# Layer-2 mixers: the output product of a token tile moved wholly into the second half of one tile, with the emptying of its bank and the row's sum moved forward

## The chip, the cores and the metric

The kernel runs on one core of a Trainium2 chip. The metric is the device time of one execution in microseconds. Before the change it is 2322.76 us, the median of three runs (2322.7 to 2325.72).

The core has a matmul engine (TensorE, PE in the profile; its weight loads are PEld), a vector engine (VectorE, DVE), a scalar engine (ScalarE, ACT), a general engine (GpSimd, POOL) and SyncE (SP), which here issues the transfers. Each runs its own list of instructions in order; semaphores hold an engine until another has finished a step.

## The reference, cut to what matters

Two layers on 1024 tokens of width 1024, in float32. The first layer mixes tokens by pooling, a convolution and a stick-breaking attention. The second, which the change touches, normalizes, projects into three mixers (a state-space mixer, windowed attention, a gated delta rule), joins their outputs into one row of 1024, multiplies it by `w_out` (the output product), normalizes the product, adds it to the residual (the row's sum), and then runs a feed-forward network. The change moves work of the two lines that compute `mix` and the first new `x`:

```python
proj = h @ w_in[l]
(a_q, a_k, a_v, s_z, s_xbc, s_dt, g_qkv, g_z, g_b, g_a) = jnp.split(proj, offs, axis=-1)
att = swa_sink_alibi(a_q, a_k, a_v, attn_sinks[l])
ssd = ssd_mixer(s_z, s_xbc, s_dt, ...)
gdn = gdn_mixer(g_qkv, g_z, g_b, g_a, ...)
mix = jnp.concatenate([att, ssd, gdn], axis=-1) @ w_out[l]
x = x + rmsnorm(mix, post_mix_norm[l])
h = rmsnorm(x, pre_ffn_norm[l])
f = (jax.nn.silu(h @ ffn_w_gate[l]) * (h @ ffn_w_up[l])) @ ffn_w_down[l]
x = x + rmsnorm(f, post_ffn_norm[l])
```

Inside the delta rule every chunk needs a triangular solve; the kernel builds the inverse by doubling, in steps of size 2, 4, 8, 16, 32 and 64.

## The kernel before

`layer2_mixers` (L2131) works on eight tiles of 128 tokens. It is a pipeline of three stages: the function `tile(n, i, t)`, which each engine has for itself, handles at once the *front* of tile n (turning the features, scores, attention, state-space mixer), the *chain* of tile i = n-1 (the triangular inverse, the delta rule) and the *output product* of tile t = n-2. `tiles` (L2226) calls it for n = 0 to 9; a number outside 0 to 7 becomes None. So tiles n = 2 to 7 have a front, a chain and a product at once; the call (None, 7, 6) has a chain and a product but no front; tile 7's own product is done by `last_chunks`.

The order on each engine is written out by hand. On TensorE one call goes through the chain's steps T2, X2, T4, X4, T8, X8, T16, X16, T32, X32, T64, X64, wt, vn, o, each a set of small matmuls that waits for a copy by ScalarE (the T copies) or a subtraction by VectorE (V) of the step before. Between them stand pieces of the front: transposes of the features (L2891), score products, transposes of the exponentials (L3111), attention, state products.

The output product is 48 matmuls of 128x512 (`output`, L2904, all recorded under the helper's line L124): two halves of 512 columns, each 8 chunks by 3 passes (high and low parts of both operands). Both halves of a tile use the same accumulator bank 7. Hence matmul 24 waits for `pc0`, ScalarE's copy of the first half out of the bank (`moved(t, 0)`, L2397), and matmul 0 of the next tile waits for `pc1`, the copy of the second half. `fill(name)` places a slice of the 48 at a named point; the table FILL (L3241) says which. Before the change the slices 0 to 32 stand from X16 to the end of the call in which the tile is t, and the slices 32 to 48, named in OWN, stand in the next call, at x2, t4, x4 and t16. FILL_END is the table of the call without a front.

Behind the product: ScalarE's copies `moved`, squares and sums (`squared`), VectorE's mean, ScalarE's root, VectorE's `scaled` (L2647, writes RAW), GpSimd's sum `x2` (L2361, adds RAW to the residual X), SyncE's write of X to memory, ScalarE's squares of X (`squared_sum`, L2422). `moved(t, 0)` writes RAW and so waits for the sum of tile t-1. On GpSimd the sum stands behind `vbt` (L2356), which waits for the chain's vn. On ScalarE `moved(t, 0)` stands behind the copy of vn, and ahead of the squares of o (L2574) that begin the delta rule's output normalization.

Of the kernel before, what the change touches and what calls it, by code (L numbers as in the profile page):

```python
# [16 lines left out]
ALU = mybir.AluOpType  # L17
# [1508 lines left out]
SH, GH, AH = 8, 4, 4  # L1526
# [604 lines left out]
def layer2_mixers(nc, block, C, W, small, feats, acs_rows, D2, room_at, h_at, h_hi, h_lo, w_out, bias_in, x_in, g_post, g_pre, x_out, U0, PS, G):  # L2131
# [4 lines left out]
    with ExitStack() as ctx:  # L2136
# [60 lines left out]
        LAST = NT - 1  # L2197
# [33 lines left out]
        def earlier(t):  # L2231

            return t - 1 if t is not None and t else None
# [66 lines left out]
        @block.gpsimd  # L2300
        def _(g):
            poolF.open(g)
            poolG.open(g)
            poolP.open(g)
            g.memset(KP[:], 0.0).then_inc(z_init, 1)
            g.memset(VP[:], 0.0).then_inc(z_init, 1)
            g.memset(zero[:], 0.0).then_inc(z_init, 1)
            g.memset(VT[:], 0.0).then_inc(z_init, 1)
            g.memset(VA[:], 0.0).then_inc(z_init, 1)
            g.wait_ge(c_here, 16)  # L2310
            g.wait_ge(z_init, 9)

            def tile(n, i, t):
                if i is not None:

                    vectF.wait(g, "kb", i)
                    tensG.wait_last(g, "wt", i)
                    poolG.done("kbg", g.tensor_tensor(heads(KBG[:], GH), heads(KB[:], GH), per(PT[:, PEA + SH:PEA + NH], GH, 64), ALU.mult))
                    if i:
                        tensD.wait_last(g, "ds", i)  # L2320
                    poolG.done("kd", g.tensor_tensor(heads(KD[:], GH), heads(NQK[:, 256:], GH), per(PT[:, PED + SH:PED + NH], GH, 64), ALU.mult))
                    vectD.wait_last(g, "s3", i)
                    poolG.done("pes", copy(g, PSC[:], PT[:, PES:PES + 2], zero))
                    scalF.wait(g, "ga", i)
                    vectG.wait_last(g, "ogz", i)
                    poolG.done("gzn", g.tensor_tensor(heads(GZN[:], GH), heads(GA[:, 0:256], GH), over(row("gdn_norm", 64), GH), ALU.mult))
                    scalF.wait(g, "qt", i)
                    tensG.wait_last(g, "o", i)
                    poolG.done("qgt", copy(g, QGT[:], QT[:, 2:4, :], zero))
                    vectF.wait(g, "qkd", i)  # L2330
                    poolG.done("qkdc", copy(g, QKDC[:], QKD[:], zero))
                if n is not None:
                    vectF.wait_last(g, "st1", n)
                    poolG.wait_last(g, "pes", n)
                    poolF.done("par", g.tensor_copy(PT[:], prm[:, n, :]))
                    g.wait_ge(f_here, 16 * n + 16)
                    tensF.wait_last(g, "yo", n)
                    poolF.done("keep0", copy(g, BC[:], F[:, B0:B0 + 4, :], zero))
                    poolF.wait_last(g, "kprev", n)
                    g.wait_ge(f_late, LATE)  # L2340
                    poolF.done("keep1", copy(g, AQK[:], F[:, AQ0:AQ0 + 3, :], zero))
                if n is not None:
                    scalF.wait(g, "xs", n)
                    vectF.wait_last(g, "yx", n)
                    poolF.done("xd", g.tensor_tensor(heads(XD[:], SH), heads(XS[:], SH), per(row("dskip", SH), SH, 64), ALU.mult))
                if n is not None:
                    tensF.wait(g, "swas", n)
                    poolF.wait(g, "keep1", n)
                    poolF.done("kprev", copy(g, KP[:], AQK[:, 2, :], zero))
                if n is not None:  # L2350
                    vectF.wait(g, "nc3", n)
                    tensG.wait_last(g, "T16", n)
                    poolF.done("nm", g.tensor_tensor(NM[:], NTRC[:].unsqueeze(1).to_broadcast([P, 4, GH, 32]),
                                                     NMASK.unsqueeze(2).to_broadcast([P, 4, GH, 32]), ALU.mult))
                    tensG.wait_last(g, "vn", n)
                    poolF.done("vbt", g.tensor_tensor(heads(VBT[:], GH), heads(VB[:, 0:256], GH), per(PT[:, PBE:PBE + GH], GH, 64), ALU.mult))  # L2356
                prod = earlier(t) if t != LAST else None
                if prod is not None:
                    vectP.wait(g, "scaled", prod)
                    g.wait_ge(x_here, 16 * (prod + 1))  # L2360
                    poolP.done("x2", g.tensor_tensor(X[:], X[:], RAW[:], ALU.add))  # L2361
                if n is not None:
                    tensF.wait(g, "att", n)
                    poolF.done("vprev", copy(g, VP[:], GA[:, 256:384], zero))
                if n is None and i is not None:
                    tensF.wait(g, "stn", LAST)
                    W.split_lo(g, U0)
                    W.split_lo(g, U0 + 1)
                    vectP.wait(g, "scaled", t)
                    g.wait_ge(x_here, 16 * (t + 1))  # L2370
                    poolP.done("x2", g.tensor_tensor(X[:], X[:], RAW[:], ALU.add))

            tiles(tile)
            vectP.wait(g, "scaled", LAST)
            g.wait_ge(x7_here, 16)
            g.tensor_tensor(X7, X7, RAW[:], ALU.add).then_inc(x7_done, 1)

        @block.scalar
        def _(a):
# [12 lines left out]
            def moved(t, hf, src):  # L2392

                tensP.wait(a, f"p{hf}", t)
                if hf == 0 and t:
                    poolP.wait(a, "x2", t - 1)
                scalP.done(f"pc{hf}", a.copy(RAW[:, cols(hf)], src))  # L2397
# [39 lines left out]
            def tile(n, i, t):  # L2437
                def product(b):
                    tensG.wait(a, f"T{b}", i)
                    tensG.wait_last(a, "X64", i) if b == 2 else tensG.wait(a, f"X{b // 2}", i)  # L2440
                    if b < 64:
                        scalG.done(f"T{b}", a.copy(TC[:].rearrange("p h t -> p (h t)"), PS[:, 5, 0:128]))
                    else:
                        scalG.done("T64", a.copy(T1[64:], heads(PS[64:, 5, 0:256], GH)))
# [112 lines left out]
                    W.split_hi(a, U0)  # L2557
                if chain:
                    product(64)
                if chain and not front:  # L2560
                    W.split_hi(a, U0 + 1)
                    moved(t, 0, bank(7))
                    squared(t, 0, SQ[:])
                if chain:
                    tensG.wait(a, "wt", i)
                    scalG.done("wt", a.mul(WT[:].rearrange("p n t -> p (n t)"), PS[:, 5, 0:256], -1.0))
                    tensG.wait(a, "vn", i)
                    scalG.done("vn", a.copy(VN[:], PS[:, 5, 256:512]))
                    if front and t is not None:
                        moved(t, 0, bank(7))  # L2570
                    elif not front:
                        squared_sum(prod, X, SQ[:])
                    tensG.wait(a, "o", i)
                    scalG.done("osq", a.activation(SQO[:], PS[:, 6, 0:256], ACT.Square))  # L2574
                    vectG.wait(a, "osc", i)
                    scalG.done("oln", a.activation(orr, oss, ACT.Ln))
                    scalG.wait(a, "oln", i)
                    scalG.done("oexp", a.activation(orr, orr, ACT.Exp, scale=-0.5))
                    if front and t is not None:
                        squared(t, 0, SQ[:])  # L2580
# [299 lines left out]
        def _(pe):  # L2880
# [58 lines left out]

            def tile(n, i, t):  # L2940
                chain, front = i is not None, n is not None
                now, then = (t if t != LAST else None), (earlier(t) if t != LAST else None)

                def fill(at):

                    first, last = (FILL if front else FILL_END)[at]
                    if at in OWN:
                        if then is not None:
                            output(then, first, last)
                    elif now is not None:  # L2950
                        output(now, first, last)

                def blocks(bank, lhs, rhs):

# [282 lines left out]
        return MixedEnd(lambda eng: tensP.wait(eng, "p1", LAST), kept, lo_done)  # L3237


OWN = ("x2", "t4", "x4", "t16")  # L3240
FILL = {"x2": (32, 34), "t4": (34, 38), "x4": (38, 42), "t16": (42, 48), "x16": (0, 3), "t32": (3, 7), "x32": (7, 11), "t64": (11, 15),  # L3241
        "x64": (15, 18), "wt": (18, 24), "vn": (24, 24), "o": (24, 24), "end": (24, 32)}
FILL_END = dict(FILL, x16=(0, 8), t32=(8, 16), x32=(16, 24), t64=(24, 32), x64=(32, 40), wt=(40, 48), end=(48, 48))


def layer2_ffn(nc, block, mixed, W, B, G, U0, hT_hi, hT_lo, feat, st, x_in, g_post, out, a_dram, w_dram):
# [919 lines left out]
```

## Time and profile before

| | |
|---|---|
| median of three runs | 2322.76 us |
| profiled execution | 2326.64 us, span from first to last instruction 2324.8 us |
| TensorE | busy 2225.0 us (96%) |
| VectorE | busy 1567.2 us (67%) |
| ScalarE | busy 924.3 us (40%) |
| GpSimd | busy 289.7 us |
| mean granted TensorE clock | 0.98 |

The layer-2 mixers lie between about 1290 and 1670 us of the span. The profile page is an average over many stages, so this stage is read from views of the trace cut to it: windows (busy time of each engine in a stretch), the chain of work (followed back from the end: what each step waited for last), and the timeline (single instructions with the idle time before them and what ended it). Times in these views are microseconds from the span's start. In the chain a piece named "issue" is time in which the engine waited for nothing that the profile shows.

### The profile page before, as it was taken

What the parts mean: (1) busy time and instruction counts of PE and PEld (TensorE: products, weight loads), DVE (VectorE), ACT (ScalarE), POOL (GpSimd) and SP (SyncE); (2) the same over time, 40 slices, a digit from 0 to 9 for tenths busy, and PEclk for the clock granted to TensorE, in tenths of its full rate; (3) what the DMA queues carried; (4) which work ended last, traced back from release to release, by engine and by line L of the source; (5) the groups of instructions that cost most, each with busy time, mean ns of one, the idle gap of its engine ahead of it and who ended that gap; (6) DMA issues with size and microseconds to landing.
All of it is one profiled execution on the core that took longest, in us unless ns stands there. A gap on an engine that the chain in (4) does not pass through costs nothing. (4 is left out here: it accounts for less than half of the span.)

```text
span 2324.8 us, 34153 instructions
## 1 busy us (share of the span) xinstructions
PE 2225.0 (96%) x12992; PEld 1828.1 (79%) x12992; DVE 1567.2 (67%) x2164; ACT 924.3 (40%) x1702; POOL 289.7 (12%) x277
## 2 busy tenths in 40 slices
PE   7999999999999999999999789898899999999997
PEld 6888888888888888887878567676687888888885
DVE  4666768866655546568788766766598777765557
ACT  4443544243333311343444535544442323224443
POOL 0212232000000000002232223232210000000000
PEclk9999999999999999999999779999999999999999
DMA  4111011244233364333331712222225434348654
GB/s 148 46 45 56 29 54 37 90 155 145 100 124 109 138 244 153 137 111 109 107 109 67 243 45 82 77 83 83 109 73 208 161 150 174 146 156 302 217 181 172
DMA packets 106808, 289.18 MB, mean 124 GB/s; under 512 B 9676, under 2 KB 35628, under 8 KB 102188
## 3 DMA queue, kind: packets, MB, share of 16 engines
q1 hardware_dynamic: 106668, 287.27, 35.1%
q8 instruction: 93, 1.52, 0.3%
q14 instruction: 47, 0.39, 0.1%
HBM read 205.14 MB, written 82.10 MB: 124 GB/s over the span
## 5 line engine op out<-in xcount | busy, mean ns | idle before, releaser
L124 PE MATMUL psG<-h_hi,w_hi 128*128 128x512 f32 (+1 forms) x624 | 165.1, 397 | 2.0 <-DVE features_T L1827 1.6
L124 PE MATMUL psG<-h_hi,w_lo 128*128 128x512 f32 (+1 forms) x624 | 161.8, 391 | 0.0
L124 PE MATMUL psG<-h_lo,w_hi 128*128 128x512 f32 (+1 forms) x624 | 161.5, 392 | 0.0
L422 POOL TENSOR_TENSOR sb_w<-sb_left 128x128 f32<-128x128 f32 (+3 forms) x96 | 96.7, 1012 | 299.1 <-DVE sb_left L549 299.1
L124 PEld LDWEIGHTS psG<-h_hi,w_hi 128*128 128x128 f32 x624 | 110.7, 190 | 23.7 <-DVE features_T L1827 2.9
L124 PEld LDWEIGHTS psG<-h_hi,w_lo 128*128 128x128 f32 x624 | 111.5, 188 | 20.0
L124 PEld LDWEIGHTS psG<-h_lo,w_hi 128*128 128x128 f32 x624 | 111.2, 189 | 20.0 <-issue 0.5
L549 DVE TENSOR_TENSOR_SCAN sb_left<-sb_left 128x128 f32<-128x128 f32 (+3 forms) x96 | 102.6, 1076 | 2.1 <-ACT sb_left L435 1.4
L1974 POOL TENSOR_TENSOR features_T<-m_bias_both 128x512 f32<-128x512 f32 x10 | 16.8, 1680 | 680.3 <-DMA m_bias_both<-in_proj_pairs 633.0
L150 ACT CAST w_hi<-w_raw 128x1024 fp32r<-128x1024 f32 x48 | 50.4, 1050 | 119.9 <-PE psG L124 67.3
L557 DVE TENSOR_TENSOR sb_w_lo<-psT,sb_w_hi 128x512 fp32r<-128x512 f32 (+1 forms) x80 | 50.0, 625 | 62.4 <-ACT sb_w_hi L443 62.0
L155 DVE TENSOR_TENSOR w_lo<-w_raw,w_hi 128x1024 fp32r<-128x1024 f32 x44 | 53.8, 1224 | 55.0 <-ACT w_hi L150 55.0
L435 ACT ACTIVATE sb_left<-psA 128x128 f32<-128x128 f32 (+3 forms) x96 | 47.1, 491 | 101.2 <-PE psA L124 52.7
L443 ACT CAST sb_w_hi<-psT 128x512 fp32r<-128x512 f32 (+1 forms) x80 | 43.5, 543 | 87.2 <-PE psT L688 87.1
L1018 ACT ACTIVATE features_T<-features_T 128x512 f32<-128x512 f32 x54 | 34.1, 632 | 90.0 <-DVE features_T L1095 89.6
L3586 DVE TENSOR_TENSOR h_ffn_lo<-ff_raw_up,h_ffn_hi 128x512 fp32r<-128x512 f32 x49 | 33.7, 690 | 42.4 <-ACT h_ffn_hi L3544 21.8
L1862 DVE SCALAR_TENSOR_TENSOR features_T<-features_T,p_par 128x1024 f32<-128x1024 f32 x42 | 59.9, 1426 | 2.7 <-ACT features_T L1733 1.7
L3586 DVE TENSOR_TENSOR features_T<-ff_y,features_T 128x512 f32<-128x512 f32 x50 | 34.5, 689 | 35.2 <-PE ff_y L124 35.2
L3586 DVE TENSOR_TENSOR w_lo<-ff_raw_up,w_hi 128x512 fp32r<-128x512 f32 x39 | 27.0, 692 | 46.1 <-ACT w_hi L3544 46.1
L124 PE MATMUL m_ps<-m_w_hi,m_a_hi 128*128 128x512 f32 x128 | 56.7, 453 | 0.2 <-ACT m_raw L2397 0.2
L124 PE MATMUL m_ps<-m_w_lo,m_a_hi 128*128 128x512 f32 x128 | 54.7, 437 | 0.0
L3452 ACT CAST ff_a_hi<-features_T 128x512 fp32r<-128x512 f32 x40 | 24.5, 622 | 70.9 <-PE psH L124 29.5
(647 smaller groups left out, 5957.3 us busy)
## 6 DMA issues: line engine op xcount, KB each, us to landing
w_raw<-in_units SPq DMA_DIRECT2D x76, 512.0 KB, 4.2
w_raw<-hidden_blocks SPq DMA_DIRECT2D x77, 256.0 KB, 2.9
merge_gates<-features_T SPq DMA_DIRECT2D x12, 1024.0 KB, 7.4
merge_gates<-merge_gates SPq DMA_DIRECT2D x12, 1024.0 KB, 4.9
features<-features_T SPq DMA_DIRECT2D x24, 512.0 KB, 3.8
w_spare<-in_units SPq DMA_DIRECT2D x22, 512.0 KB, 4.2
hidden_blocks<-features_T SPq DMA_DIRECT2D x11, 1024.0 KB, 3.9
down_sums<-w_spare SPq DMA_DIRECT2D x22, 512.0 KB, 3.4
```

Source lines behind the costliest of these rows:

```text
L124: return pe.matmul(out, lhs, rhs, start=first, stop=last, skip_group_check=True)
L150: act.copy(self.hi[c % 2][:] if dest is None else dest, self.raw[c % 2][:]).then_inc(self.hi_done, 1)
L155: dve.tensor_tensor(self.lo[c % 2][:] if dest is None else dest, self.raw[c % 2][:], hi.bitcast(F32), ALU.subtract).then_inc(self.lo_done, 1)
L422: pool.tensor_tensor(w, left_chunk(S, 1), left_chunk(S), ALU.subtract).then_inc(w_ready, 1)
L435: act.activation(left_chunk(S), A[:, 0:row_chunk(S)[1]], ACT.Sigmoid, scale=-1.0).then_inc(keep_done, 1)
L443: act.copy(w_hi[n % 2][:, 0:m], wT[n % 2][:, 0:m]).then_inc(w_hi_done, 1)
L549: dve.tensor_tensor_scan(back, back, back, start, ALU.mult, ALU.min).then_inc(scan_done, 1)
L557: dve.tensor_tensor(w_lo[n % 2][:, 0:m], wT[n % 2][:, 0:m], w_hi[n % 2][:, 0:m].bitcast(F32), ALU.subtract).then_inc(w_lo_done, 1)
L1018: act.activation(dst, src, func).then_inc(gated, 1)
L1862: dve.scalar_tensor_tensor(acc[r], raw[r][:, t:t + T], par[:, c, t:t + 1], acc[r], ALU.mult, ALU.add).then_inc(step if t else conv_out, 1)
L3452: act.copy(a_slot(q)[0], left(kind, q)).then_inc(a_hi_done, 1)
L3586: TT = lambda o, a, b, op: dve.tensor_tensor(o, a, b, op)
```

## The change

The table of slices is rewritten: OWN goes, and all 48 matmuls of tile t stand in the call in which it is t, from x16 to the end, with slices at vn and o that were empty. ScalarE's `moved(t, 0)` moves from behind the copy of vn to behind step 64 (the copy of T64), ahead of the copy of wt. GpSimd's sum x2 of the earlier tile moves ahead of `vbt`. Nothing is added or removed; 48 matmuls are issued for each tile as before.

```diff
@@ gpsimd, tile
-                    tensG.wait_last(g, "vn", n)
-                    poolF.done("vbt", g.tensor_tensor(heads(VBT[:], GH), heads(VB[:, 0:256], GH), per(PT[:, PBE:PBE + GH], GH, 64), ALU.mult))
                 prod = earlier(t) if t != LAST else None
                 if prod is not None:
                     vectP.wait(g, "scaled", prod)
                     g.wait_ge(x_here, 16 * (prod + 1))
                     poolP.done("x2", g.tensor_tensor(X[:], X[:], RAW[:], ALU.add))
+                if n is not None:
+                    tensG.wait_last(g, "vn", n)
+                    poolF.done("vbt", g.tensor_tensor(heads(VBT[:], GH), heads(VB[:, 0:256], GH), per(PT[:, PBE:PBE + GH], GH, 64), ALU.mult))
@@ scalar, tile
                 if chain:
                     product(64)
+                if front and t is not None:
+                    moved(t, 0, bank(7))
...
                     scalG.done("vn", a.copy(VN[:], PS[:, 5, 256:512]))
-                    if front and t is not None:
-                        moved(t, 0, bank(7))
-                    elif not front:
+                    if not front:
                         squared_sum(prod, X, SQ[:])
@@ tensor, tile
-                    first, last = (FILL if front else FILL_END)[at]
-                    if at in OWN:
-                        if then is not None:
-                            output(then, first, last)
-                    elif now is not None:
-                        output(now, first, last)
+                    table = FILL if front else FILL_END
+                    if now is not None and at in table:
+                        output(now, *table[at])
@@ tables
-OWN = ("x2", "t4", "x4", "t16")
-FILL = {"x2": (32, 34), "t4": (34, 38), "x4": (38, 42), "t16": (42, 48), "x16": (0, 3), "t32": (3, 7), "x32": (7, 11), "t64": (11, 15),
-        "x64": (15, 18), "wt": (18, 24), "vn": (24, 24), "o": (24, 24), "end": (24, 32)}
-FILL_END = dict(FILL, x16=(0, 8), t32=(8, 16), x32=(16, 24), t64=(24, 32), x64=(32, 40), wt=(40, 48), end=(48, 48))
+FILL = {"x16": (0, 4), "t32": (4, 8), "x32": (8, 14), "t64": (14, 18), "x64": (18, 24), "wt": (24, 30), "vn": (30, 36), "o": (36, 42), "end": (42, 48)}
+FILL_END = {"x16": (0, 8), "t32": (8, 16), "x32": (16, 24), "t64": (24, 32), "x64": (32, 40), "wt": (40, 48)}
```

The order of instructions on the engines shows it. First TensorE at the start of a call, before: the blocks of T2, eight turned features, the group x2, the blocks of X2, seven turned features, and the group t4. `m_w_hi` and `m_w_lo` with a number are one chunk of the weight, `m_a_hi` and `m_a_lo` the turned row of the tile.

```order
L2895 MATMUL m_ps<-m_v_blocks,m_nm 32x32 x16
L2891 MATMUL m_ps<-c_ident,m_feat 128x128 x8
L124 MATMUL m_ps<-m_w_lo_12186,m_a_hi_12116 128x512
L124 MATMUL m_ps<-m_w_hi_12179,m_a_hi_12116 128x512
L2895 MATMUL m_ps<-m_t_blocks,m_vt_blocks 32x32 x16
L2891 MATMUL m_ps<-c_ident,m_feat 128x128 x7
L124 MATMUL m_ps<-m_w_hi_12179,m_a_lo_12118 128x512
L124 MATMUL m_ps<-m_w_lo_12187,m_a_hi_12116 128x512
L124 MATMUL m_ps<-m_w_hi_12180,m_a_hi_12116 128x512
L124 MATMUL m_ps<-m_w_hi_12180,m_a_lo_12118 128x512
```

The same place on TensorE in the changed kernel (lines are shifted by one), as far as X4 and the first turned columns of the joined row:

```order
L2896 MATMUL m_ps<-m_v_blocks,m_nm 32x32 x16
L2892 MATMUL m_ps<-c_ident,m_feat 128x128 x8
L2896 MATMUL m_ps<-m_t_blocks,m_vt_blocks 32x32 x16
L2892 MATMUL m_ps<-c_ident,m_feat 128x128 x7
L2896 MATMUL m_ps<-m_v_blocks,m_nm 32x32 x16
L2892 MATMUL m_ps<-c_ident,m_feat 128x128 x4
L2896 MATMUL m_ps<-m_t_blocks,m_vt_blocks 32x32 x16
L3042 MATMUL m_ps<-c_ident,m_mix 128x128 x2
```

The ten matmuls of the product between T2 and X4 are gone, and the steps of the chain and the turned features follow each other directly.

Second, TensorE between the attention product and o, before. `m_gdn_state,m_wt` begins vn, `m_gdn_state,m_qgt` begins o.

```order
L2895 MATMUL m_ps<-m_ga,m_ptr 128x64
L2895 MATMUL m_ps<-m_gdn_state,m_wt 128x128
L2895 MATMUL m_ps<-m_vbt,m_vt 128x64 x2
L2895 MATMUL m_ps<-m_gdn_state,m_wt 128x128
L2895 MATMUL m_ps<-m_vbt,m_vt 128x64 x2
L2895 MATMUL m_ps<-m_xdt,m_sd 128x64 x4
L2895 MATMUL m_ps<-m_gdn_state,m_qgt 128x128
```

The same place on TensorE in the changed kernel, from the attention product to the start of vn:

```order
L2896 MATMUL m_ps<-m_ga,m_ptr 128x64
L124 MATMUL m_ps<-m_w_hi_12178,m_a_hi_12117 128x512
L124 MATMUL m_ps<-m_w_hi_12178,m_a_lo_12119 128x512
L124 MATMUL m_ps<-m_w_lo_12186,m_a_hi_12117 128x512
L124 MATMUL m_ps<-m_w_hi_12179,m_a_hi_12117 128x512
L124 MATMUL m_ps<-m_w_hi_12179,m_a_lo_12119 128x512
L124 MATMUL m_ps<-m_w_lo_12187,m_a_hi_12117 128x512
L2896 MATMUL m_ps<-m_gdn_state,m_wt 128x128
```

Six matmuls of the product's second half now stand ahead of vn, and six more, in the same way, between `m_xdt,m_sd` and `m_gdn_state,m_qgt`, ahead of o.

Third, ScalarE from the copy of T64 (L2444) to the squares of o, before:

```order
L2444 COPY m_t_12158<-m_ps 64x256
L2566 ACTIVATE m_wt<-m_ps 128x256
L2568 COPY m_vn<-m_ps 128x256
L2397 COPY m_raw<-m_ps 128x512
L2574 ACTIVATE m_sqo<-m_ps 128x256
```

The same place on ScalarE in the changed kernel:

```order
L2445 COPY m_t_12158<-m_ps 64x256
L2398 COPY m_raw<-m_ps 128x512
L2569 ACTIVATE m_wt<-m_ps 128x256
L2571 COPY m_vn<-m_ps 128x256
L2575 ACTIVATE m_sqo<-m_ps 128x256
```

The copy of the first half into RAW now stands directly behind the copy of T64, and the squares of o directly behind the copy of vn.

## Rows read from the trace of the kernel before

**Rows 1.** Windows, one tile's three stretches: each engine's busy us, granted clock, DMA.

```profile
core 0: us, PE busy (x) PEld busy (x) DVE busy (x) ACT busy (x) POOL busy (x), PEclk, DMA share, GB/s
1485.50:1492.00 6.50, 6.50 (x159) 5.07 (x159) 5.21 (x12) 5.51 (x20) 4.71 (x6) 1.00 0.30 85
1492.00:1508.80 16.80, 12.73 (x241) 9.56 (x240) 15.38 (x30) 10.32 (x32) 3.18 (x3) 0.99 0.32 96
1508.80:1526.50 17.70, 17.68 (x124) 14.63 (x124) 7.53 (x19) 4.66 (x13) 4.61 (x6) 0.92 0.20 75
```

**Rows 2.** Chain of work in order of time, one tile: start us, length us, what.

```profile
1476.16 7.53 PE m_ps L2895 x68
1483.69 1.84 PE m_ps L124 x8
...
1486.93 0.47 PE m_ps L124 x2
...
1488.70 0.93 PE m_ps L124 x4
...
1490.60 0.92 PE m_ps L124 x4
...
1506.70 2.07 ACT m_scores L2550 x8
...
1508.82 1.11 PE m_ps L3111 x4
1509.93 1.71 PE m_ps L124 x4
...
1513.39 0.70 PE m_ps L124 x3
1514.09 1.64 PE m_ps L2895 x16
1515.73 1.45 PE m_ps L124 x6
```

**Rows 3.** Timeline around T4's copy: start us, length us, engine, line, operation.

```profile
1488.83 1.04 POOL L119 TENSOR_TENSOR m_bc<-m_feat,m_zero 128x512 f32<-128x512 f32 x1
...
1489.10 0.79 DVE L2695 TENSOR_SCALAR small_cols<-small_cols 128x2 f32<-128x2 f32 x1
...
1491.10 0.28 ACT L2442 COPY m_t_blocks<-m_ps 128x128 f32<-128x128 f32 x1
```

**Rows 4.** One line's view, L2695: duration ns min/median/max, first and last start.

```profile
L2695 DVE TENSOR_SCALAR small_cols<-small_cols x8: 153/612/792, 1317.8 to 1611.2; 128x2 f32<-128x2 f32 x8
```

**Rows 5.** Timeline, X4 of the call with n = 2 (idle time before it).

```profile
1366.94 0.45 PE L2895 MATMUL m_ps<-m_t_blocks,m_vt_blocks 32*32 32x32 f32 x32 [0.91 <-ACT m_t_blocks L2442]
```

**Rows 6.** Timeline, second half of a tile: scaled row, vbt, sum, first emptying.

```profile
1507.13 1.24 DVE L2647 SCALAR_TENSOR_TENSOR m_raw<-m_raw,small_cols,m_gpost 128x1024 f32<-128x1024 f32 x1
...
1520.22 0.61 POOL L2356 TENSOR_TENSOR m_vbt<-m_vb,m_par 128x256 f32<-128x256 f32 x1 [14.12 <-PE m_ps L2895]
...
1520.79 2.35 POOL L2361 TENSOR_TENSOR m_x<-m_x,m_raw 128x1024 f32<-128x1024 f32 x1
...
1523.22 0.58 ACT L2397 COPY m_raw<-m_ps 128x512 f32<-128x512 f32 x1 [2.68 <-POOL m_x L2361]
```

**Rows 7.** Windows, the stretch behind the score transposes (columns as in rows 1).

```profile
1509.00:1512.00 3.00, 3.00 (x14) 2.16 (x14) 0.00 (x0) 1.01 (x1) 0.00 (x0) 0.54 0.00 0
```

**Rows 8.** Timeline, the first four score transposes.

```profile
1507.83 0.66 PE L3111 MATMUL m_ps<-c_ident,m_scores 128*128 128x128 f32 x4 [2.79 <-ACT m_scores L2550]
```

**Rows 9.** Chain of work, the call without a front: group t16, emptying, group x16.

```profile
1617.03 2.35 PE m_ps L124 x6
...
1619.40 0.59 ACT m_raw L2397
...
1620.13 2.50 PE m_ps L124 x8
```

**Rows 10.** Timeline, the same call: low half of the last two chunks.

```profile
1618.47 0.41 DVE L2636 TENSOR_TENSOR m_a_lo<-m_ps,m_a_hi 128x256 fp32r<-128x256 f32 x1
```

More of the change, by code:

```diff
@@ L2941, in tile @@
                 chain, front = i is not None, n is not None
-                now, then = (t if t != LAST else None), (earlier(t) if t != LAST else None)
+                now = t if t != LAST else None
                 def fill(at):
-                    first, last = (FILL if front else FILL_END)[at]
-                    if at in OWN:
-                        if then is not None:
-                            output(then, first, last)
-                    elif now is not None:
-                        output(now, first, last)
+                    table = FILL if front else FILL_END
+                    if now is not None and at in table:
+                        output(now, *table[at])
                 def blocks(bank, lhs, rhs):
```

## The prediction

> **What bounds the kernel now.** I read the chain of work first, then the windows of one tile, then the timeline inside it. A steady token tile of the layer-2 mixers lasts 41.0 us and falls into three stretches [rows 1]. In the first (6.5 us, steps T2 to X4) TensorE is busy throughout. In the middle (16.8 us) VectorE is busy 15.4 us and TensorE has 4 us of slack. In the last (17.7 us) TensorE is busy without a gap while VectorE works 7.5 us. The chain says the same [rows 2]: it runs on TensorE from the score transposes (L3111, 1508.82) round to X4 of the next tile, and on VectorE and ScalarE between X4 and the four exponentials (1506.70). So a product matmul (L124) costs its full time where it stands in the last or first stretch, and nothing in the middle one, where DVE sets the pace. The reader should count, in rows 2, which L124 groups of a tile are links of the chain: 4 in t64, 3 in x64, 6 in wt, 8 in end, then 2, 4 and 4 in x2, t4, x4. That is 31 of 48; the other 17 (t16, x16, t32, x32) are hidden.
>
> **The change part by part.**
>
> *Product matmuls in the last stretch.* Now they are t64 4, x64 6, wt 6, vn 6, o 6, end 6: 34, against 21. Priced by groups of the chain [rows 2]: x64 grows from three (0.70 us) to six (1.45), +0.75; vn and o are two new groups of six, +2.90; end shrinks from eight (1.84) to six, -0.39. Together +3.26; by thirteen single matmuls at 1.84/8 = 0.23 it would be 2.99. I take 3.2 us a tile. Nothing covers it: the vn and o groups go into a piece of 68 matmuls that the chain shows unbroken (7.53 us), so ScalarE's copies behind wt and vn are already covered by the matmuls there. It applies to the six tiles that have a product and a front, 2 to 7: 6 x 3.2 = +19.2 us.
>
> *Product matmuls taken out of the first stretch.* Gone are 0.47 + 0.93 + 0.92 = 2.32 us [rows 2]. The bounds are 0 and -2.32. How much returns depends on what is late next, and that is the copy of T4 on ScalarE, for which X4 waits. It started at 1491.10 and took 0.28 [rows 3], so it was done at 1491.38, while the chain has X4's turn at 1490.60 + 0.92 = 1491.52: TensorE's own queue and that copy were late by nearly the same. Token tile 2 has no second half of a product to place yet, and there X4 stands idle 0.91 us for this very copy [rows 5]. The copy moves forward only as far as ScalarE's queue ahead of it does. That queue waits for VectorE's two-column step L2695, which lasted 0.79 us and ended at 1489.89, as GpSimd's copy m_bc did at 1489.87 [rows 3]; the shortest of its eight lasted 0.153 [rows 4]. GpSimd's queue comes from the output step's normalization, which ScalarE starts behind the emptying of the first half, and that waited 2.68 us for the sum [rows 6]. With the sum out of the way and two matmuls fewer in end, I put GpSimd's copy 0.5 us earlier relative to T2, and X4 with it. I take -0.45 us, nearest to rows 5, in the five tiles 3 to 7: -2.3 us.
>
> A rule of the Trainium skill bears on that: page "SBUF — State Buffer", section "Who interferes with whom", says that a VectorE step of this kind and a GpSimd one that need the same port do not share it, the later waits until the earlier has ended. By that rule, the trace agrees (0.79 against 0.153 us), the step ends with GpSimd's copy and moves with it; were it slow by itself, only some 0.1 us a tile would come back and the sum would be 1.8 us higher.
>
> *The middle stretch.* t16 loses its six, x16 gains one, x32 gains two. The two delay X32 by 0.46 us, and ScalarE's copies behind it end about as late as the row mean on VectorE that ScalarE waits for there; I take +0.08 us a tile, +0.5 in all, with bounds 0 and 6 x 0.46 = 2.8. VectorE covers the rest.
>
> *First half's emptying moved behind step 64.* One copy of 0.58 us [rows 6]. The group wt must now wait for it, behind which the whole of TensorE's queue stands. It can start when x64 ends; then TensorE runs X64 and half of the attention product, 1.64 us [rows 2]. So it is covered, with about 0.9 us to spare; without that cover it would cost up to 0.6 us x 6. ScalarE's copies behind wt and vn stand behind it and come over 2 us later.
>
> *The sum ahead of vbt on GpSimd.* The sum needs the scaled row, ready at 1507.13 + 1.24 = 1508.37, and lasts 2.35 us: it ends near 1510.7 instead of 1523.1 [rows 6], before the copy just named wants the buffer. vbt, which it passes, waited 14.12 us for vn and still does, so it has over 9 us to spare; VectorE, which works 7.5 us in this stretch, has room beside the sum. SyncE's write of the sum keeps its place in SyncE's queue and only finds it ready. Nothing on the path besides the 0.45 us above.
>
> *Half clock.* TensorE stands idle 2.79 us before the score transposes [rows 8], and in the stretch behind it the mean granted clock is 0.54 [rows 7], so nearly all of it runs at the 1.2 GHz level. What it costs: the second four transposes take 1.11 against 0.66 us, and t64's four matmuls 1.71 against 0.93 [rows 2, 8], 1.2 us a tile, in each of the six. In the changed kernel the idle time is shorter by the two matmuls in x32, some 2.3 us. Bounds are 0 and -7.2 us; I take that two tiles of six escape, -2.4.
>
> *The last tile* (no front). The sixteen matmuls of the earlier product leave T2 to T16. T16's group of six took 2.35 us, ScalarE's emptying 0.59, and only then, at 1620.13, the last whole product began [rows 9]. What it waits for instead is the low half of its left operand, done at 1618.47 + 0.41 = 1618.88 [rows 10]; with the earlier T4, 1618.5. That gives -1.6 us, bounds 0 and -3.7 (sixteen at 0.23). All that follows up to vn is TensorE's, so it carries through.
>
> *Sum:* 19.2 - 2.3 + 0.5 - 2.4 - 1.6 = +13.4 us. The rows come from an execution of 2326.64 us (span 2324.8); the median of the runs is 2322.76, 3.9 us below, and the difference is put on the median: 2336.2 us. A measurement of this kernel can tell about 0.2% (4.6 us) from no change.
>
> **The rivals.**
>
> *The first stretch gives everything back.* If T4's copy did not hold X4, all 2.32 us would return in five tiles: another 5 x 1.87 = 9.4 us, sum +4.0, 2326.8 us, which is not slower by what can be told. It decides from the point where the T4 copy starts over 2 us earlier than now after T2. For it: TensorE is 100% busy there now [rows 1]. Against it: rows 5. Chance 0.09.
>
> *The vn and o groups lie in waits.* If TensorE would otherwise stand there for ScalarE's copies, 6 x 2.9 = 17.4 us fall out of the sum: -4.0, 2318.8 us. Against it speaks the unbroken piece of 68 [rows 2]. Chance 0.04.
>
> *A second stretch at half clock in each tile.* The first and middle stretches lose sixteen matmuls, so TensorE stands idle before X4 and T16, and the clock may fall there as well. Price as behind the transposes, 1.2 us x 6 = 7.2, and no tile escapes the old one (2.4): sum +23.0, 2345.8 us. For it: the fall after 2.79 us of idle time [rows 8]. Against it: by the terms above the idle time before X4 is 2.32 - 0.45 = 1.9 us at most, and much of what would run slowly lies beside VectorE's work. The Trainium skill, page "TensorE: Matmul & The Clock Gate", section "Loop structure matters more than you think", advises to keep matmuls back to back because TensorE goes cold while it waits; by that rule this rival is the case to fear, and no row here shows such a fall in the first stretch. Chance 0.11.
>
> *The change does not do what it says*: the order of the instructions shows that the matmuls, the copy and the sum have moved. 0.01.
>
> **How the numbers follow.** The forecast has 0.72, the remaining 0.03 are spread on both sides. Its own range is +6 (half clock gone in all six tiles, 4.8 us more, and 1.0 us a tile given back in the first stretch, 2.7 more) to +20 (nothing given back there, the clock as before, nothing in the last tile). To leave no more than 2 in 10 outside, the lower end goes to the first rival, 2327, and the upper to just short of the third, 2345. Slower by over 0.2%: nearly all of the forecast, the third rival and part of the rest, 0.83. Within 0.2%: the first rival, most of the second and the forecast's low tail, 0.12. Faster: 0.05, the second with a little of the clock.
>
> **What would show it.** Right: in the profile of the changed kernel the tile takes 43 to 44 us; the chain shows L124 groups of six behind x64, wt, vn, o and end and none before X4; X4 carries an idle time that names the T4 copy; ScalarE's first emptying has no wait for the sum. Wrong: a first stretch shorter than 5 us (first rival), TensorE idle before vn or o in the old profile's sense (second), or a granted clock below 1 in the first stretch (third). The forecast fails above all if the piece of 68 hides waits that the trace puts down to matmul time.

## The result and the profile after

The changed kernel takes 2346.26 us (median of four, 2344.07 to 2348.76); the kernel before, run beside it, 2324.24 us (four, 2322.7 to 2327.72). The ratio is 1.0093, interval 1.0075 to 1.0111: slower by 22.0 us, where +13.4 was forecast. The profiled execution took 2347.9 us, its span is 2346.1 us, 21.3 above that of before.

Windows of one tile in the changed kernel (busy time of each engine, granted clock, DMA). The first three are cut, to within 0.1 us, at the starts of T2, X4, the second four score transposes, and the next T2; two shorter ones follow.

```profile
core 0: us, PE busy (x) PEld busy (x) DVE busy (x) ACT busy (x) POOL busy (x), PEclk, DMA share, GB/s
1497.55:1503.46 5.91, 3.82 (x116) 3.05 (x116) 4.29 (x10) 4.35 (x16) 4.34 (x6) 1.00 0.35 107
1503.46:1521.20 17.74, 13.84 (x270) 10.82 (x270) 15.54 (x31) 10.82 (x34) 3.12 (x4) 0.90 0.29 86
1521.20:1541.90 20.70, 20.67 (x134) 17.10 (x134) 8.29 (x20) 5.46 (x15) 4.59 (x7) 0.92 0.21 64
1503.70:1507.10 3.40, 3.40 (x71) 2.96 (x57) 3.04 (x6) 1.78 (x6) 1.04 (x1) 0.52 1.11 335
1520.70:1524.10 3.40, 3.08 (x11) 2.03 (x10) 0.01 (x1) 1.58 (x4) 2.36 (x1) 0.53 0.00 0
```

[rows 1] were cut at rounded times. Cut at the starts of the same steps (1485.46, 1491.45, 1508.82, 1526.48), that tile of before has 5.99, 17.37 and 17.66 us, 41.02 in all. Now it is 5.91, 17.77 and 20.74, or 44.42. The first stretch has 2.1 us of idle TensorE, the last none. In tiles 3 to 7 there are now two stretches at the 1.2 GHz level: the one behind the score transposes, as before [rows 7], and a new one just behind X4. Tile 2 had a second one before the change already, between X4 and the transposes; it is longer now.

Chain of work of the same tile, in order of time (start us, length us, what); it answers to [rows 2]:

```profile
1521.23 1.11 PE m_ps L3109 x4
1522.34 1.71 PE m_ps L124 x4
1524.05 1.81 PE m_ps L2896 x12
1525.86 1.39 PE m_ps L124 x6
...
1528.89 1.45 PE m_ps L124 x6
...
1531.96 1.45 PE m_ps L124 x6
...
1535.59 1.44 PE m_ps L124 x6
...
1540.65 1.39 PE m_ps L124 x6
1542.04 0.38 PE m_ps L2896 x32
```

All 34 matmuls of t64, x64, wt, vn, o and end are links, with no wait between them. The second four transposes still take 1.11 us and the four of t64 1.71, the half-clock durations of before.

Timeline of the first stretch, around T4's copy; it answers to [rows 3, 5]:

```profile
1500.07 1.03 POOL L119 TENSOR_TENSOR m_bc<-m_feat,m_zero 128x512 f32<-128x512 f32 x1
...
1501.07 0.82 POOL L119 TENSOR_TENSOR m_aqk<-m_feat,m_zero 128x384 f32<-128x384 f32 x1
1501.19 0.73 DVE L2696 TENSOR_SCALAR small_cols<-small_cols 128x2 f32<-128x2 f32 x1 [0.49 <-ACT m_mix L2484]
...
1503.13 0.28 ACT L2443 COPY m_t_blocks<-m_ps 128x128 f32<-128x128 f32 x1
...
1503.46 0.45 PE L2896 MATMUL m_ps<-m_t_blocks,m_vt_blocks 32*32 32x32 f32 x32 [2.05 <-ACT m_t_blocks L2443]
...
1504.33 1.49 PE L2892 MATMUL m_ps<-c_ident,m_mix 128*128 128x128 f32 x6
```

X4 stands idle for T4's copy, which starts 5.58 us after T2 against 5.64 before. GpSimd's m_bc did come forward, from 3.37 to 2.52 us after T2. But VectorE's two-column step starts at 3.64 us after T2 in both kernels, when ScalarE's squares (m_mix) end, and now it lies beside GpSimd's next copy, m_aqk, and ends with that one (1501.92 and 1501.89). The last row is the six transposes of m_mix at half clock.

ScalarE's emptying of the first half and GpSimd's sum, from the timelines of those engines; they answer to [rows 6]:

```profile
1527.29 0.58 ACT L2398 COPY m_raw<-m_ps 128x512 f32<-128x512 f32 x1 [2.09 <-PE m_ps L124]
...
1520.79 2.36 POOL L2359 TENSOR_TENSOR m_x<-m_x,m_raw 128x1024 f32<-128x1024 f32 x1 [2.36 <-DVE m_raw L2648]
1534.78 0.61 POOL L2362 TENSOR_TENSOR m_vbt<-m_vb,m_par 128x256 f32<-128x256 f32 x1 [11.63 <-PE m_ps L2896]
```

The sum now waits only for the scaled row, and the copy only for TensorE.

### The profile page after: what moved, and what is told of

Its sections match the earlier page's. It is cut to its first block, busy times and chain, and to the rows that moved or that the text cites. A ratio compares the mean times of both kernels' runs of the same rounds, so it can differ in the third digit from the quotient of the medians.

```text
span 2346.1 us, 34153 instructions
## 1 busy us (share of the span) xinstructions
PE 2231.9 (95%) x12992; PEld 1835.7 (78%) x12992; DVE 1567.8 (67%) x2164; ACT 924.7 (39%) x1702; POOL 285.7 (12%) x277
## 3 DMA queue, kind: packets, MB, share of 16 engines
q8 instruction: 93, 1.52, 0.3%
## 4 chain that ended last, share of the span: by engine, by line
PE 73%; DVE 9%; issue 8%; ACT 4%; POOL 2%; DMA 2%; SPq 0%; POOLq 0%; ACTq 0%; DVEq 0%
PE psG L124 26%; PE ff_y L124 11%; PE psH L124 11%; PE mg_y L124 10%; PE m_ps L2896 5%; PE m_ps L124 3%; DVE features_T L3582 2%; POOL sb_w L422 2%; PE o_ps L124 1%; PE psO L124 1%; DVE mg_t_raw L1095 1%; PE psA L124 1%; PE psT L688 1%; PE m_ps L2892 1%; DVE features_T L1862 1%
## 5 line engine op out<-in xcount | busy, mean ns | idle before, releaser
L124 PE MATMUL m_ps<-m_w_hi,m_a_lo 128*128 128x512 f32 x128 | 52.5, 420 | 0.0
```

Of the source, the lines that this page charges most:

```text
L124: return pe.matmul(out, lhs, rhs, start=first, stop=last, skip_group_check=True)
```

## The experiments

In this table each kernel's tile is cut as above; the last column counts product matmuls of the slices between T2 and X4, from T8 to the transposes, and behind them.

| kernel | first us | middle us | last us | tile us | slices |
|---|---|---|---|---|---|
| before | 5.99 | 17.37 | 17.66 | 41.02 | 10, 17, 21 |
| changed | 5.91 | 17.77 | 20.74 | 44.42 | 0, 14, 34 |
| ten back (e2) | 6.53 | 17.49 | 17.04 | 41.06 | 10, 14, 24 |
| T4's copy early (e4) | 3.81 | 19.42 | 20.87 | 44.10 | 0, 14, 34 |
| before, gap filled (e6) | 6.55 | 17.39 | 14.02 | 37.96 | 10, 28, 10 |
| changed, gap filled (e7) | 5.91 | 17.75 | 17.04 | 40.70 | 0, 24, 24 |

**The two moves alone (e1).** The changed kernel's places for the copy and the sum, with the table of before:

```diff
-FILL = {"x16": (0, 4), "t32": (4, 8), "x32": (8, 14), ...}
+OWN = ("x2", "t4", "x4", "t16")
+FILL = {"x2": (32, 34), "t4": (34, 38), "x4": (38, 42), "t16": (42, 48), "x16": (0, 3), ...}
```

> The changed kernel's places for the copy (behind step 64) and for the sum (ahead of vbt), with the old table of slices. Theory A (the table costs it all, the two moves cost nothing): as the kernel before, 2322 to 2327 us, tile 41.0 us, ScalarE's wait of 2.7 us for the sum gone. Theory B (the copy, which TensorE now waits for, or the sum beside VectorE's work costs something): 0.6 us in each of six tiles or more, 2327 to 2334 us, with an idle time of TensorE that names the copy L2398.

Measured 2327.5 us, ratio 1.0004 (0.9992 to 1.0016). The moved copy and the moved sum cost and bring nothing that can be told; the change's time is in the slices. The clock can move the time too: the profiled execution of this kernel was the longest of its eleven, 2341.62 us, and in its tile 2 the granted clock is 0.55 in the 30 us from 1388.00 on, and the tile takes 55.62 us, against 43.44 in the kernel before.

**Ten matmuls back in the first stretch (e2).**

```diff
-FILL = {..., "wt": (24, 30), "vn": (30, 36), "o": (36, 42), "end": (42, 48)}
+OWN = ("x2", "t4", "x4")
+FILL = {"x2": (38, 40), "t4": (40, 44), "x4": (44, 48), ..., "wt": (24, 30), "vn": (30, 34), "o": (34, 38), "end": (38, 38)}
```

> The changed kernel, but the last ten matmuls of a tile's product stand again at x2, t4 and x4 of the next call (vn 4, o 4, end 0). So 34 matmuls lie outside the middle stretch, as in the changed kernel, but 10 of them in the first stretch. Theory A (in the first stretch ten matmuls are hidden behind ScalarE's copy of T4 and keep the clock up, in the last stretch each costs 0.23 us): last stretch 24 against 21 before, so tile 41.7 us, granted clock 1.0 in the first stretch, 2327 to 2331 us. Theory B (a matmul costs the same in either stretch, since TensorE is busy in both): as the changed kernel, 2343 to 2347 us.

Measured 2326.15 us, ratio 1.0004 (0.9991 to 1.0017): all 22 us are gone. Windows of one tile, and the score transposes in the timeline:

```profile
1486.38:1492.91 6.53, 6.06 (x127) 4.61 (x126) 5.78 (x12) 5.50 (x18) 4.91 (x7) 1.00 0.24 84
1492.91:1510.40 17.49, 12.38 (x270) 9.51 (x271) 15.46 (x31) 10.87 (x34) 3.67 (x4) 1.00 0.32 92
1510.40:1527.44 17.04, 17.04 (x124) 14.23 (x124) 7.01 (x17) 4.18 (x11) 4.07 (x5) 1.00 0.27 78
```

```profile
1509.41 0.66 PE L3112 MATMUL m_ps<-c_ident,m_scores 128*128 128x128 f32 x4 [2.40 <-ACT m_scores L2551]
1510.40 0.66 PE L3112 MATMUL m_ps<-c_ident,m_scores 128*128 128x128 f32 x4 [0.33 <-ACT m_scores L2551]
```

The granted clock is 1.00 in all three stretches, and so in tiles 4 to 7; in tiles 2 and 3 it still falls behind the transposes. The last stretch is 3.70 us shorter than in the changed kernel: ten matmuls at 0.23 are 2.3, the other 1.4 is the half clock behind the transposes. The middle one is 0.28 shorter with the same slices: that is the half clock behind X4. The first stretch is 0.62 us longer, not 2.3, and even that is no time of the ten matmuls: TensorE waits 0.47 us at X4 for T4's copy. That copy starts 6.19 us after T2 instead of 5.58, because ScalarE comes to the copy of T2 only 1.42 us after T2, straight from its squares of X (L2423), instead of 0.53.

**Eleven matmuls left out (e3).** The six of vn and five of o are not computed, so a part of the product's second half is missing.

```diff
-"vn": (30, 36), "o": (36, 42), "end": (42, 48)}
+"o": (41, 42), "end": (42, 48)}
```

> The changed kernel without eleven of the 48 product matmuls in tiles 2 to 7 (all six of vn, five of o), so part of each product's second half is left out. Theory A (they cost their full time there): 11 x 0.24 = 2.6 us x 6 = 16 us less, 2328 to 2333 us. Theory B (vn and o groups lie in waits for ScalarE's copies, the loss is the half clock in the first stretch): under 5 us less, 2341 us or more, with TensorE idle before vn and o.

Measured 2332.96 us, ratio 1.0037 (1.0019 to 1.0054), 13.3 us below the changed kernel. By 0.23 each, 66 of them are 15.2: they cost nearly their full time. But the clock is mixed into this difference. Behind the transposes the half clock stayed, and all eight ran at it; in the tile shown it lasts 10.2 us instead of 3.4. Behind X4 it is gone in tiles 3 to 7, although X4 stands idle as long as in the changed kernel. X4 and the transposes in the timeline, and the window that starts at X4:

```profile
1493.60 0.45 PE L2896 MATMUL m_ps<-m_t_blocks,m_vt_blocks 32*32 32x32 f32 x32 [2.07 <-ACT m_t_blocks L2443]
...
1510.09 2.10 PE L3109 MATMUL m_ps<-c_ident,m_scores 128*128 128x128 f32 x8 [2.40 <-ACT m_scores L2551]
```

```profile
1493.60:1498.00 4.40, 4.17 (x124) 3.45 (x124) 3.83 (x7) 2.48 (x7) 1.17 (x2) 1.00 1.09 323
```

A price without the clock in it comes from e2 and e6: their last stretches, with 24 and 10 product matmuls and both at a granted clock of 1.00, are 17.04 and 14.02 us long, or 0.22 us for each of the fourteen. So no wait was hidden in the last stretch.

**T4's copy earlier in ScalarE's queue (e4).**

```diff
@@ scalar, tile
+                    product(4)
                     vectG.wait(a, "ysc", i)
                     scalG.done("yln", ...)
...
-                if chain:
-                    product(4)
```

> The changed kernel with ScalarE's copy of T4 moved from behind the copies z and ga to behind the squares of y. Theory A (X4 waits for this copy only because of its place in ScalarE's queue): TensorE's 2 us of idle time before X4 goes, X4 stands 1.5 to 2 us earlier, VectorE then holds V4 with what stands ahead of it and 0.5 us a tile returns, and if the clock stays up in the first stretch 0.4 us more: 2340 to 2344 us. Theory B (something else holds the first stretch): X4 keeps its place, 2346 us.

Measured 2344.3 us, ratio 1.0078 (1.0052 to 1.0103), not told apart from the changed kernel. Timeline of TensorE: X4, and what comes behind it, in the tile behind that of the table (T2 at 1494.92).

```profile
1498.74 0.45 PE L2895 MATMUL m_ps<-m_t_blocks,m_vt_blocks 32*32 32x32 f32 x32
...
1500.67 0.44 PE L3041 MATMUL m_ps<-c_ident,m_mix 128*128 128x128 f32 x2 [1.48 <-ACT m_ga L2499]
```

X4 no longer waits for the copy and starts 2.1 us sooner after T2, but the next step waits 1.48 us for ScalarE's copy of m_ga, and the middle stretch is 1.65 us longer in the tile of the table. First and middle stretch together are 0.45 us shorter than in the changed kernel (23.23 against 23.68), so that much was due to the copy's place in the queue. For the rest the limit is the work of VectorE and ScalarE, and T4's copy is only the place where TensorE meets it.

**Ten more matmuls in the first stretch (e5).** Products of the two low halves are added to the bank; the last stretch keeps its 34.

```diff
+OWN = ("x2", "t4", "x4")
+FILL = {"x2": (48, 50), "t4": (50, 54), "x4": (54, 58), "x16": (0, 4), ..., "end": (42, 48)}
@@ output
+                    if m >= 6 * KC:
+                        k = (m + 5) % KC
+                        x = weights_pass(pe, PS[:, 7, :], chunk(t, k)[1], w_lo[k][:, cols(1)], False, m == 57)
```

> The changed kernel with ten matmuls of its kind MORE: between T2 and X4 of each following call ten additional products (low half of the operand by low half of the weights, two behind x2, four behind t4, four behind x4) are added to the same bank; nothing is taken out elsewhere, so the last stretch still has 34. It separates the price of the half clock from the price of the place. Theory A (the idle time in the first stretch lets the granted clock fall, there and again behind the score transposes, and that costs about 1.3 us a tile behind the transposes and 0.25 in the middle): the clock is 1.0 in both, first stretch 6.5 us instead of 5.9, middle 17.5 instead of 17.75, last 19.4 instead of 20.74, so about 1.0 us a tile gained although more is computed; against it 2.3 us more in the call without a front: about 2343 us, 2340 to 2346. Rival (the clock has nothing to do with that stretch): ten more matmuls cost 0.6 us in five tiles and 2.3 us in the last, 2346.3 + 5.3 = about 2351.5 us.

Measured 2360.37 us, ratio 1.0144 (1.0122 to 1.0167): both theories missed. Windows of one tile (X4 starts at 1458.61), and its score transposes:

```profile
1452.62:1458.60 5.98, 5.98 (x126) 4.61 (x125) 4.32 (x10) 4.41 (x16) 4.34 (x6) 1.00 0.31 88
...
1464.80:1468.20 3.40, 2.90 (x21) 2.09 (x24) 3.14 (x4) 1.66 (x3) 0.00 (x0) 0.56 0.01 2
1475.00:1485.20 10.20, 9.05 (x30) 6.72 (x30) 1.58 (x3) 3.56 (x12) 2.36 (x1) 0.52 0.00 0
```

```profile
1476.15 2.10 PE L3120 MATMUL m_ps<-c_ident,m_scores 128*128 128x128 f32 x8 [2.40 <-ACT m_scores L2551]
```

The ten are hidden (5.99 us from T2 to X4), and the clock no longer falls behind X4. But it falls further on, between T16 and X16, where TensorE has just waited 0.89 and 1.16 us ahead of T16 and behind it, and behind the transposes the half clock lasts 10.2 us instead of 3.4. The tile is 47.74 us, 3.32 longer than in the changed kernel: 2.49 of it lie behind the start of the transposes, 0.83 ahead of it. So filling the first stretch was not by itself what kept the clock up in e2. One more thing moved with the ten: the product now ends behind x4 of the next call, so its bank is emptied and the row's sum made later than in the changed kernel. What this did to the clock was not separated.

**The idle time ahead of the score transposes filled (e6, e7).** A new place "ptr" behind X32. In the kernel before eleven matmuls go there, in the changed one ten:

```diff
                 level_x(32)
+                fill("ptr")
...
 (before)
-"t64": (11, 15), "x64": (15, 18), "wt": (18, 24), ..., "end": (24, 32)}
+"ptr": (11, 22), "t64": (22, 24), "x64": (24, 24), "wt": (24, 24), ..., "end": (24, 32)}
 (changed)
-"t64": (14, 18), "x64": (18, 24), "wt": (24, 30), ...}
+"ptr": (14, 24), "wt": (24, 30), ...}
```

> The kernel before with eleven matmuls of the first half moved out of the stretch behind the score transposes (t64, x64, wt) into the idle time of TensorE ahead of them, behind X32; two stay in t64, eight in end, and the slices between T2 and T16 stay as they were. Theory A (a product matmul costs its full time behind the transposes and nothing where TensorE stands idle for the exponentials): 11 x 0.23 = 2.5 us a tile go in six tiles, -15 us, about 2311 us; if the granted clock stays up behind the transposes because the 2.8 us of idle time are filled, another 1.2 x 6, about 2304 us. Range 2302 to 2314. Rival (the exponentials are held by what TensorE does there, or VectorE and ScalarE slow down beside it): the middle stretch grows by what the last loses, 2322 to 2327 us.

> The changed kernel with the ten matmuls of t64 and x64 moved into the same idle time ahead of the score transposes; wt, vn, o and end keep six each. Theory A: 10 x 0.23 = 2.3 us a tile go in six tiles, 2346.3 - 14 = about 2332 us; if the granted clock stays up behind the transposes another 1.2 x 6, about 2325 us; the fall behind X4 stays, since nothing is put there. Range 2322 to 2334. Rival: as for the other kernel, no gain, 2343 to 2348 us.

Measured: in the kernel before 2305.16 us, ratio 0.9912 (0.9894 to 0.993), faster than both kernels by over 20 us; in the changed one 2323.55 us, ratio 0.9995 (0.9982 to 1.0008), back at the time of before. Windows of one tile of the first, then of the second:

```profile
1472.13:1478.68 6.55, 6.07 (x126) 4.61 (x126) 5.80 (x12) 5.47 (x18) 4.91 (x7) 1.00 0.26 81
1478.68:1496.07 17.39, 16.13 (x284) 12.08 (x285) 15.45 (x31) 10.95 (x34) 3.23 (x3) 1.00 0.32 94
1496.07:1510.09 14.02, 14.00 (x110) 11.68 (x110) 7.07 (x17) 4.07 (x11) 5.28 (x5) 1.00 0.26 95
```

```profile
1482.38:1488.29 5.91, 3.81 (x116) 3.04 (x115) 4.29 (x10) 4.35 (x16) 4.34 (x6) 1.00 0.39 103
1488.29:1506.04 17.75, 16.20 (x281) 12.51 (x281) 15.55 (x31) 10.87 (x34) 3.17 (x4) 0.90 0.29 87
1506.04:1523.08 17.04, 17.04 (x124) 14.34 (x124) 8.36 (x20) 5.50 (x15) 4.62 (x7) 1.00 0.29 78
```

In both the middle stretch is as long as without the added matmuls (17.39 against 17.37, 17.75 against 17.77): they are hidden. The last stretch shrinks by 3.64 and 3.70 us, of which eleven and ten matmuls at 0.23 are 2.5 and 2.3, and the half clock behind the transposes the rest, 1.1 and 1.4. In the second kernel the fall behind X4 stays (0.90 in the middle), since nothing was put there. The first gives 0.56 us of its gain back in the first stretch, where TensorE again meets T4's copy.

## Why the prediction came out short

The direction was right, the size not: 22.0 us against 13.4. The profiled span grew by 21.3 us. Stretch by stretch, over the six tiles with a front and a product:

| term | predicted us | measured us |
|---|---|---|
| last stretch, thirteen more | +19.2 | +18.5 (2.93 to 3.21 a tile) |
| half clock behind the transposes | -2.4 | none, contained in the row above |
| first stretch | -2.3 | -0.4 (0.08 in five tiles) |
| middle stretch | +0.5 | +4.0 (1.67, 0.88, 0.29, 0.40, 0.40, 0.40) |
| call without a front | -1.6 | -0.6 up to X32 |

The remaining -0.2 lies ahead of and behind these. The largest miss is the middle stretch, which the prediction had bounded at 2.8. In the order of the prediction:

- **Product matmuls in the last stretch.** Right, in place and size. All 34 are links of the chain, e3 shows that taking eleven out returns nearly their full time, and e2 against e6 gives 0.22 us for each. The second rival, that vn and o lie in waits, falls with it.
- **Product matmuls taken out of the first stretch.** The failing step is "I put GpSimd's copy 0.5 us earlier relative to T2, and X4 with it." The copy came 0.85 us earlier; X4 did not. VectorE's step can't start before ScalarE's squares end, 3.64 us after T2, and there the next GpSimd copy was already running. Rows 3 showed one copy ending with the step; that the next one stands right behind it in GpSimd's queue was not read. The Trainium skill, page "SBUF — State Buffer", section "Who interferes with whom", has the later of two such steps wait for the port until the earlier has ended; the trace agrees with it again (0.73 us beside m_aqk, ends 0.03 us apart). The rule was right and its use here was not: moving one copy away frees the step only if no other takes its place. Even a free step would have brought at most 0.58 us (0.73 less the 0.153 of [rows 4]), since the squares ahead of it end 3.64 us after T2 in both kernels. That T4's copy holds X4 was right (2.05 us idle), and so the first rival falls too; in e4, with T4's copy out of the way, TensorE next waits 1.48 us for the m_ga copy.
- **Middle stretch.** The two matmuls more in x32 cost 0.12 us (17.49 in e2, which has these slices and no half clock, against 17.37), near the 0.08 of the prediction. What was missed is the half clock behind X4, another 0.28, and in the first of the six tiles, +1.67 us; there too the granted clock was low for longer than before. Why the second of the six took 0.88 us more stays open.
- **Copy and sum moved.** Right: nothing, by e1. The copy's cover held.
- **Half clock.** "I take that two tiles of six escape" is the other failing step: none did. The idle time shrank from 2.79 to 2.40 us, and the second four transposes took 1.11 us as before. The third rival, a second stretch at half clock, came true in tiles 3 to 7, and tile 2 had such a stretch before the change already (granted clock 0.51 from 1375.30 to 1378.70), which the prediction did not count: its chance, 0.11, was too low. Its condition was met, TensorE idle for 2.05 us ahead of X4. The sign named for it, a granted clock below 1 in the first stretch, did not show: the clock is 1.00 there and 0.90 in the middle. Its price was too high, since most of what ran slowly lay beside VectorE's work; that its 2345.8 us was nearly met owes as much to the first stretch giving back next to nothing.
- **The call without a front.** The cause was right: the last whole product waited for the low half of its operand and began 10.18 us after T2 instead of 11.70, 1.52 sooner. Of that 0.9 was lost again, because its first six matmuls ran at half clock, where in the kernel before the first two did. Timeline of that call:

```profile
1640.91 0.77 PE L124 MATMUL m_ps<-m_w_hi,m_a_hi 128*128 128x512 f32 x1 [0.92 <-DVE m_a_lo L2732]
1641.48 0.63 PE L124 MATMUL m_ps<-m_w_hi,m_a_lo 128*128 128x512 f32 x1
```

What stays open is what decides whether the clock falls behind an idle time. The Trainium skill, page "TensorE: Matmul & The Clock Gate", section "Loop structure matters more than you think", advises back-to-back matmuls because TensorE goes cold in a wait. The runs with the gap filled agree with it (granted clock 1.00 behind the transposes in e6 and e7). But e2 has the same 2.40 us of idle time as the changed kernel, e3 and e5, and in its tiles 4 to 7 the clock stayed up; and ahead of X4 e3 has the 2.07 us of the changed kernel and no fall behind it. The measurement decides, so the idle time alone does not tell.

## What to carry to other kernels

Find for each stretch of a pipelined loop the engine that sets its end, and move work of an engine from the stretch that it bounds into its idle time in another; this change did the opposite, and the gap ahead of the score transposes took eleven matmuls free of charge. When a step is held by a neighbour's instruction, read the next instruction in that neighbour's queue as well before counting on a gain. Where work is taken out of a stretch, price the clock as well as the time: the new idle time can slow what comes behind it, as it did behind X4 in the changed kernel, though not in e3.

## What the runs showed that was not expected

- The same idle time of 2.40 us ahead of the eight score transposes was followed by four different things: no fall (e2 in tiles 4 to 7, four transposes in 0.66 us), a fall within the second four (changed kernel, 1.11 us), all eight at half clock (e3 in most tiles, and tile 3 of e2, 2.10 us), and all eight with 10.2 us of half clock in all (e5, and one tile of e3).
- More TensorE work in a stretch can make the loop slower without lying on the path: in e5 ten hidden matmuls a tile, and with them a later end of the product, went with 14 us more than the changed kernel took (12.6 us by the profiled spans), and what the windows show for it is a longer time at the 1.2 GHz level further on. Why the fall moved and grew there was not settled.
